# Two routing stages reordered: filler products between the transposes, in other PSUM banks

### What is the reference?

```python
def first_block(x, mem, ...):
    for l in range(DEPTH):                       # DEPTH = 2, 256 tokens, D = 1024, float32
        ...                                      # projections, attention, conv, memory attention
        mix = merged @ w_out[l]
        x = layer_norm(DEEPNORM_ALPHA * x + mix, ln1_g[l], ln1_b[l])
        f = grouped_moe(x, w_router, router_bias, w_exp_gate[l], w_exp_up[l], w_exp_down[l])
        x = layer_norm(DEEPNORM_ALPHA * x + f, ln2_g[l], ln2_b[l])
    return x

def grouped_moe(x2d, w_router, router_bias, w_gate, w_up, w_down):
    logits = x2d @ w_router + router_bias        # 16 experts in 4 groups
    scores = softmax(logits)
    ...                                          # best group, its 2 best experts, weights of the two
    ...                                          # each token's row goes through its 2 experts:
    h = silu(xblk @ w_gate[e]) * (xblk @ w_up[e])
    return h @ w_down[e]                         # weighted, summed back by token

def reference(x, mem, ...):
    x = first_block(x, mem, ...)
    return second_block(x, c_2, ctx_2, ...)      # uses a second context, ctx_2
```

### Which lines change?

- The four last chunks of filler 0 stood behind the token rows. Two of them now stand between the token rows of the first 128 tokens and those of the second, and two behind the ranks.
- Filler 1 stood behind the turned context (layer 0) or behind the gain rows (layer 1). Now two chunks of it follow each pair of turned context chunks, or four chunks follow each half of the gain rows.
- The fillers write banks 2 and 5 in place of 3 and 2.
- ScalarE loads the Exp table behind the four token copies in place of ahead of them, and copies filler 0 out behind the Exp and the Sigmoid table in place of ahead of them.
- The products of `cbT` of layer 0 are 512 columns wide in place of 256, and in layer 1 the first half of each token block of `ymT` is made 256 wide in place of 512.

```diff
-FILL_BANKS = (3, 2)
+FILL_BANKS = (2, 5)
...
-            def token_blocks(src):
+            def token_blocks(src, width):
...
-                        for k in range(CC):
-                            ins = mm(bank[b][:], src[:, k, tc * P:tc * P + P], w[:, k, 512 * half:512 * half + 512],
-                                     start=(k == 0), stop=(k == CC - 1))
+                        step = 512 if half else width
+                        for c in range(0, 512, step):
+                            for k in range(CC):
+                                ins = mm(bank[b][:, c:c + step], src[:, k, tc * P:tc * P + P],
+                                         w[:, k, 512 * half + c:512 * half + c + step],
+                                         start=(k == 0), stop=(k == CC - 1), more=(c + step < 512))
...
-            def turned_input(n, who):
+            def turned_input(n, who, between=None):
 
                 for c in range(0, DC, 2):
+                    if between and c:
+                        between(c - 2, c)
                     b = ring_bank(who)
...
-                unit(cbT, conv_sums, summed=ROWS_SUMMED[l] + 2, kh=CC // 2, width=256)
+                unit(cbT, conv_sums, summed=ROWS_SUMMED[l] + 2, kh=CC // 2, width=256 if l else 512)
...
-                token_blocks(ymT)
+                token_blocks(ymT, 256 if l else 512)
...
                 token_rows(0)
+                filler(0, 4, 6)
                 token_rows(1)
                 xtok_copied = (s_read["act"], C.value("read_act"))
-                filler(0, 4, DC)
...
                 full(mm(bank[6][:, 0:16], ones[:], onehot[0][:, 1, :], start=False, stop=True), 6, "dve")
+                filler(0, 6, DC)
                 if l == 0:
                     pe.wait_ge(s_ctx_loaded, 16)
-                    turned_input("ctx_2", "act")
+                    turned_input("ctx_2", "act", lambda k0, k1: filler(1, k0, k1))
+                    filler(1, 6, DC)
                 else:
-                    for j in range(2):
-                        gain_row(mix_diag[:, 8 * j:8 * j + 8, :], (0, 1))
-                filler(1, 0, DC)
+                    gain_row(mix_diag[:, 0:8, :], (0, 1))
+                    filler(1, 0, 4)
+                    gain_row(mix_diag[:, 8:16, :], (0, 1))
+                    filler(1, 4, DC)
...
-                table_of(ACT.Exp)
                 for i in range(2 * TC):
                     copy_chunk(xtok[:, i // 2, 512 * (i % 2):512 * (i % 2) + 512], 512)
...
-                filler_copied(0)
+                table_of(ACT.Exp)
                 act.wait_ge(s_logit_max, C.next("logit_max"))
                 fn(tiny[:, 34:36], tiny[:, 34:36], ACT.Exp).then_inc(s_logit_exp, 1)
                 table_of(ACT.Sigmoid)
+                filler_copied(0)
```

### What does the profiler show before the change?

The page is one execution under the profiler, slowest core; times in us unless marked ns, Lnnn a source line. Parts: engine busy times, 40 slices in busy tenths (PEclk is TensorE's granted clock), DMA queues, the critical chain, the costliest instruction groups (busy, mean ns, idle before and its releaser), DMA issues.

```text
span 2273.6 us, 24803 instructions
## 1 busy us (share of the span) xinstructions
PE 2213.3 (97%) x9837; PEld 1401.5 (62%) x9837; DVE 1150.3 (51%) x1938; ACT 451.0 (20%) x1027; POOL 3.1 (0%) x20
## 2 busy tenths in 40 slices
PE   9999999999999999999999998999999999999998
PEld 7765445544467765446444585788888888554453
DVE  3765874211137267752111247775556433577666
ACT  2002401211121014123111226420000102352110
POOL 0000000000000000000000000000000000000000
PEclk9999999999999999999999999999999999999999
DMA  8345844699984349335999902003222125303340
GB/s 348 143 185 229 363 165 167 254 423 428 427 336 148 148 174 423 144 148 208 418 429 427 418 5 112 1 1 111 75 77 86 53 101 196 137 10 148 139 176 19
DMA packets 36577, 454.71 MB, mean 200 GB/s; under 512 B 5240, under 2 KB 7146, under 8 KB 8810
## 3 DMA queue, kind: packets, MB, share of 16 engines
q1 hardware_dynamic: 33296, 449.85, 49.0%
q10 hardware_dynamic: 3162, 3.21, 0.4%
HBM read 452.00 MB, written 1.05 MB: 199 GB/s over the span
## 4 chain that ended last, share of the span: by engine, by line
PE 80%; DMA 8%; DVE 7%; DVEq 2%; issue 1%; ACT 1%; SPq 0%; POOLq 0%; POOL 0%; ACTq 0%
PE banks L579 77%; DMA ring<-in_w_exp_up 8%; PE banks L1657 1%; PE banks L732 1%; DVE tiny L3164 1%; DVE tiny L2497 1%; DVE ring L2948 1%; DVE arena L2511 0%; DVE arena L2205 0%; DVE ring L2242 0%; DVE arena L3179 0%; DVE arena L2216 0%; DVE banks L2494 0%; DVEq L2217 0%; PE banks L1122 0%
## 5 line engine op out<-in xcount | busy, mean ns | idle before, releaser
L579 PE MATMUL banks<-ring,arena 128*64 128x512 f32 (+2 forms) x3346 | 960.8, 545 | 15.3 <-DMA ring<-in_w_exp_up 6.2
L579 PEld LDWEIGHTS banks<-ring,arena 128*128 128x128 f32 (+1 forms) x3346 | 452.8, 166 | 492.7 <-issue 458.8
L579 PE MATMUL banks<-arena 128*128 128x128 f32 (+6 forms) x1568 | 237.9, 344 | 6.3 <-ACT arena L2168 2.7
L579 PE MATMUL banks<-X,ring 128*128 128x256 f32 x1024 | 223.6, 380 | 0.5 <-DVE arena L2450 0.5
L579 PEld LDWEIGHTS banks<-X,ring 128*128 128x128 f32 x1024 | 195.1, 191 | 29.1 <-issue 2.3
L579 PEld LDWEIGHTS banks<-arena 128*128 128x128 f32 (+2 forms) x1568 | 154.0, 174 | 64.9 <-issue 30.3
L579 PE MATMUL banks<-arena,ring 128*128 128x256 f32 (+1 forms) x736 | 178.7, 399 | 2.4 <-ACT arena L1999 2.3
L579 PEld LDWEIGHTS banks<-arena,ring 128*128 128x128 f32 x736 | 138.9, 190 | 38.7 <-issue 16.4
L2341 DVE TENSOR_TENSOR arena<-arena,banks 128x512 f32<-128x512 f32 x16 | 11.0, 687 | 279.9 <-ACT arena L1805 279.9
L579 PE MATMUL banks<-ring 128*128 128x256 f32 x616 | 137.0, 379 | 0.0
L579 PEld LDWEIGHTS banks<-ring 128*128 128x128 f32 x616 | 117.0, 190 | 16.3 <-issue 0.5
(11 more groups left out here) (358 smaller groups left out, 1908.1 us busy)
## 6 DMA issues: line engine op xcount, KB each, us to landing
ring<-in_w_in SPq DMA_DIRECT2D x38, 2048.0 KB, 12.4
ring<-in_w_exp_gate SPq DMA_DIRECT2D x32, 2048.0 KB, 13.5
ring<-in_w_exp_up SPq DMA_DIRECT2D x32, 2048.0 KB, 16.6
ring<-in_w_exp_down SPq DMA_DIRECT2D x32, 2048.0 KB, 12.1
ring<-in_w_ada SPq DMA_DIRECT2D x24, 2048.0 KB, 11.3
ring<-in_w_ffn SPq DMA_DIRECT2D x22, 2048.0 KB, 7.8
ring<-in_w_out SPq DMA_DIRECT2D x8, 2048.0 KB, 12.7
ring<-in_w_down SPq DMA_DIRECT2D x8, 1408.0 KB, 6.3
```

The costliest lines, as they stand in the source:

```text
L579: ins = nc.tensor.matmul(out, weights, moving, start=start, stop=stop)
```

### What were the times without the change?

| what | value |
|---|---|
| median of 3 runs | 2276.39 us (2276.06 to 2276.96) |
| profiled execution, time | 2275.37 us |
| its span | 2273.6 us |
| TensorE (PE) busy | 2213.3 us, 97% |
| TensorE weight loads (PEld) busy | 1401.5 us, 62% |
| VectorE (DVE) busy | 1150.3 us, 51% |
| ScalarE (ACT) busy | 451.0 us, 20% |
| granted TensorE clock, mean | 0.996 |
| read from HBM | 452.00 MB, 199 GB/s over the span |

### What was predicted before the run?

TensorE, busy 97% of the span, was taken as the bound. Gains less idling, 2.3 us in layer 0 and 2.1 in layer 1, less 0.3 for lost fit, made 4.1 us: 2272.3 us, range 2270.2 to 2275.6.

### What happened to the run time?

New time over old: 0.9974, so close to no change.

The changed kernel took 2270.70 us (median of 10 runs, 2269.55 to 2271.64) against 2276.06 us before (10 runs): 5.4 us less, ratio 0.9974 with a 95% interval of 0.9967 to 0.9982. That is 0.26% faster, with an interval from 0.18% to 0.33%.

A forecast was written before the change was run, and what follows sets the result against it.

The forecast's parts named there:

- The filler bank: Routing stages, both layers: filler 0 no longer begins late behind the vector read of bank 3, gaining 0.87 us per layer.
- Filler between context transposes and gain rows: Layer 0 context transposes lose their 0.87 us wait to filler; 0.3 us is allowed for the gain rows of layer 1.
- Filler between the token rows: Token transposes of both layers: two filler steps cover about 1.3 us in which the second half waits for its banks.
- Idling for the choice: At the ranks: TensorE arrives early and idles 0.7 us in layer 0 and 0.4 in layer 1, counted against the gains.
- The widths: Wider products of layer 0 and narrower ones of layer 1 move the same columns; nothing counted for them.
- The weights of the experts: Expert stage: up-weight waits 6.2 us in all, gain kept; one chance in five transfers do not follow, time near 2276.
- 0.3 us had been taken off: Deduction of 0.3 us for lost fit from the summed gains of both layers.

### Why the prediction missed: a half clock read as a bank wait, and program length counted as nothing

The prediction gave 2272.3 us with a range of 2270.2 to 2275.6 and its highest chance, 0.51, to no change beyond 0.2%. The kernel took 2270.7 us, 5.4 us less than before (ratio 0.9974, 0.9967 to 0.9982). The time lies in the range and the direction of the sum was right, but the highest chance lay on the wrong outcome, and the sum came near by luck. It forecast 4.1 us. The two profiles differ by 4.9 us, of which 0.58 us lies ahead of any changed code, so the change is worth 4.3 us there. Inside it, 2.6 us forecast for the token rows did not come, 1.1 us of idling set against it did not come either, and 1.44 us came where nothing had been counted.

The main cause of the gain: TensorE was busy 97% of the span, and the change took away waits of TensorE in the two routing stages: 0.87 us for a bank in each layer, 0.87 us for a copy of the context in layer 0 and some smaller ones, 3.5 us in the trace with the gaps around them. With the product widths put back, which leaves the routing changes alone, the kernel took 2272.39 us against 2275.72 (ratio 0.9983, 0.9974 to 0.9992), 3.3 us less. Beside it the trace shows 1.44 us at a stop of TensorE behind the experts of layer 0 that the shorter program no longer meets; 0.65 us of all this was lost again in and behind the expert stages.

- **The filler bank: right, slightly small.** It was forecast that the first filler would no longer wait for the vector read of the last product, 0.87 us in each layer. The idle entries went, and the lead of the changed kernel grew by 1.08 us up to there in layer 0, 0.08 of it at the wider products, and by 1.00 us in layer 1.
- **Filler between context transposes and gain rows: right.** Forecast 0.87 and 0.3 us; 1.10 us was won from filler 0 to the expert selection in layer 0, and 0.35 us in layer 1. With this part alone, the stretch from the ranks to the selection shrank by 1.1 us in layer 0.
- **Filler between the token rows: wrong, and nothing was won.** The prediction took the sixteen token transposes' 3.65 us, against 1.15 us for eight others, as 1.3 us of waiting for banks that filler could cover. They were long because TensorE's granted clock was 0.5, that is 1.2 instead of 2.4 GHz, from 396.5 to 400.0 us, right behind the router's 16-column products. In the changed kernel the same stretch slowed the filler: its four records took 3.21 us, against 1.88 us at full clock a little later. From the first token transpose to the ranks it was 6.92 us before with four filler chunks and 5.18 us after with two; the difference, 1.74 us, is the two chunks moved behind the ranks. The kernel before with this move alone shows it best: in layer 1 of that execution the clock stayed up, and the same stretch with four chunks took 5.24 us, against 6.84 us in layer 1 of the kernel before. The 1.6 us between them is what 3.4 us at half clock cost, and no wait for banks is left. The rows of [0.87] idle time stood in brackets; this 1.3 us did not, and that should have raised the question what made a busy engine slow.
- **Idling for the choice: wrong, offset by the former.** It was forecast that TensorE would reach the ranks 0.7 and 0.4 us ahead of the choice. The half clock held it until 0.57 us behind the choice in layer 0 and 0.88 us in layer 1. Where filler was also placed among the logits, so that the clock stayed up, this wait appeared, 0.75 and 0.43 us, close to the forecast; that kernel took 2268.51 us against 2276.60 (ratio 0.9964, 0.9950 to 0.9978), in five executions.
- **The widths: counted as nothing, worth 1.44 us in the trace.** The prediction counted nothing because the products move the same columns, and in that it was right: the lead grew only from 0.58 to 0.66 us across the wide ones. But layer 0 has 28 matmul records fewer, and a stop of 1.18 us is gone that stood after the 20th of the 32 records of the key products, which the memory attention makes behind the experts. It stood in all five traces with the old widths and in none of the three whose layer 0 has 28 records fewer. With 32 records added elsewhere in layer 0 and the wide products kept, 4 more in sum than before, it came back 4 records earlier, 1.91 us after the 16th. A second stop of 1.52 us came behind the experts of layer 1, and the time was 2274.83 us against 2276.60 (ratio 0.9993, 0.9983 to 1.0003). That the number of instructions ahead decides is so shown; that TensorE waits there for instructions is inferred: no wait in the code stands there, and each of the seven stops ended 1.30 to 1.49 us after the end of a 16 KB packet of the instruction queue. The Trainium skill, "Runtime: NRT & Kernel Launch", section "Instruction fetch mechanics", says that instructions come in blocks of 16 KiB, one after the other, and that a taken branch to a block not yet loaded makes the engine wait for a fetch. The trace agrees as far as it shows: 82 instruction packets carried 1.34 MB, 16 KB each, and the stop of layer 0 lies behind the branch that skips the experts' overflow rounds.
- **The weights of the experts: nearly as forecast.** The wait for the up weights rose from 6.2 to 6.9 us over the span, and the lead shrank by 0.48 us across the expert stage of layer 0 and by 0.17 us behind the selection of layer 1, 0.65 us where 0.3 us had been taken off. Most of the gain was kept.

Left open: the widths alone measured no gain in the median (2276.52 against 2275.72 us, ratio 0.9999, 0.9990 to 1.0008), although the stop was gone in their trace. There the half clock lasted 6.8 us in both routing stages, which takes back 3.4 us more than in the profile before. The mean granted clock of each execution says that this was common for that kernel: it was 0.994 in 5 of 11 executions, and in none of 33 of the kernel before. Why it is so is open. Between executions of equal clock the widths alone gained 0.9 us (at 0.995) and 0.5 us (at 0.996, two executions), the new filler banks alone 1.7 and 1.4 us, the filler between context transposes and gain rows alone 1.0 and 1.0 us, and the filler between the token rows alone -0.1 and 1.6 us. These are indications: a clock rounded to a thousandth leaves 2.3 us of the span open. So the 1.44 us is shown as a stop that went, and as a time gained by that part alone it is not proven. The moved table loads and copies of ScalarE were not measured alone; the wait for the context copy went without them too.

### What carries over to other kernels?

When a group of instructions is long without an idle entry, read the granted clock of that stretch before calling it a wait; filler behind a row of small products was itself slowed here (3.21 us for records that take 1.88), while the same filler among them kept the clock up in the one execution profiled. A bank choice was worth about the idle entry that it removed (1.0 us for 0.87), so look which read ends last and take a bank that was read earlier. An edit that moves no work can still move a stop in the instruction supply, so compare the entries put down to "issue" on both sides. When single parts are small, compare executions of like granted clock as well as medians.

### What did the runs show of the hardware that was not expected?

TensorE's clock fell to half with the engine shown as fully busy: 4.50 of 4.50 us in the stretch of the logits ahead of the fall. At two later places of the same execution, at 1379.67 and 2021.38 us, it fell during an idle wait of TensorE, of 2.66 and 2.15 us. The stretch at half clock was 3.4 us in some executions and 6.8 us in others of nearly the same code, and in one execution it came in layer 0 and not in layer 1; each 3.4 us costs 1.7 us, more than most parts of this change are worth, and the medians of single parts could not be told apart for that reason. The Trainium skill, "TensorE: Matmul & The Clock Gate", section "What's actually happening", states that the array's clock is gated to 1.2 or 2.4 GHz by how busy the engine has been of late. The trace shows both levels, 0.5 and 1.0, and shows also that the busy column of the profile does not tell which of the two will be granted.
